# Dilated and memory attention with the values as weights

### What is the reference?

```python
# dilated: 128 queries of one residue class against the previous and the own block of 128 keys
s = einsum('brnqkgd,brnskd->brnkgqs', qs, kb) * HEAD_DIM ** -0.5
s = where(band_ok, s, -inf); m = max(s); e = exp(s - m); l = sum(e)
o = einsum('brnkgqs,brnskd->brnqkgd', e / l, vb); lse = m + log(l)
# memory: 256 keys, no mask
p = softmax(einsum('nthd,nmhd->nhtm', q, mk) * HEAD_DIM ** -0.5)
oc = einsum('nhtm,nmhd->nthd', p, mv)
```

### Which lines change?

The operands of the value product change places: the values of one head are the weights (64 columns), the transposed probabilities stream (128 columns). The two heads of a pair write to the two halves of the output's partitions, and their products alternate. The result in `w_OP` now has the head's dimension on the partitions. ScalarE copies it to a new SBUF buffer `w_oT` (`gather`), and one unit later TensorE transposes it back, three (memory: two) transposes per unit, into a bank of `w_TP`, which the transposes of the probabilities also use in turn; ScalarE then copies it to `w_o` as before (`out`), with a strided view for the dilated units. `w_oT` has two buffers.

```diff
--- before.py
+++ after.py
@@ -516,6 +516,21 @@
     RING = 6
     OUTS = 5
 
+    banks, bank_users = {}, []
+    for u, U in enumerate(units):
+        for i in range(2):
+            banks["turn", u, i] = len(bank_users)
+            bank_users.append(("probs", upto[u] + i + 1))
+        if u >= 2:
+            banks["back", u - 2] = len(bank_users)
+            bank_users.append(("out", u - 1))
+        if U.pairs == 3:
+            banks["turn", u, 2] = len(bank_users)
+            bank_users.append(("probs", upto[u] + 3))
+    for u in range(NU - 2, NU):
+        banks["back", u] = len(bank_users)
+        bank_users.append(("out", u + 1))
+
     def group_of(t):
         return max(g for g in range(GROUPS) if STARTS[g] <= t * P)
 
@@ -536,10 +551,11 @@
         PT = sb("PT", [P, RING, 4, P])
         o = sb("o", [P, OUTS, PW])
         linv = sb("linv", [P, 2, 4])
+        oT = sb("oT", [P, 2, 3, P])
         SC = [[ctx.enter_context(nc.psum_tensor(f"w_SC{a}{s}", [P, 2, 2 * P], F32)) for s in range(2)]
               for a in range(2)]
         TP = [ctx.enter_context(nc.psum_tensor(f"w_TP{i}", [P, 4, P], F32)) for i in range(2)]
-        OP = [ctx.enter_context(nc.psum_tensor(f"w_OP{i}", [P, 8, HD], F32)) for i in range(2)]
+        OP = [ctx.enter_context(nc.psum_tensor(f"w_OP{i}", [P, 4, P], F32)) for i in range(2)]
 
         const_in, c_in = sem("const_in"), sem("c_in")
         keys_in = [sem(f"keys_in{g}") for g in range(GROUPS)]
@@ -547,6 +563,7 @@
         zeroed, gathered, s_ready, s_biased, exp_done, p_turned, pT_ready, pv_done, inverted, o_out = (
             sem(n) for n in ("zeroed", "gathered", "s_ready", "s_biased", "exp_done", "p_turned", "pT_ready", "pv_done",
                              "inverted", "o_out"))
+        oT_ready, turned_back = sem("oT_ready"), sem("turned_back")
         stored = [sem(f"stored{i}") for i in range(OUTS)]
         block = ctx.enter_context(nc.Block())
 
@@ -593,7 +610,7 @@
                 slot = T_CQ + i
                 sp.dma_start(cq[:, i, :].rearrange("p (t c) -> p t c", c=P),
                              qkT[0:SEQ, slot * P:(slot + 1) * P].rearrange("(t p) c -> p t c", p=P)).then_inc(c_in, 16)
-            sp.wait_ge(pv_done, upto[NT])
+            sp.wait_ge(pv_done, 2 * upto[NT])
             dilated_values(2)
 
         @block.gpsimd
@@ -662,33 +679,47 @@
                         pe.matmul(score(i, s)[:, P * U.blocks[0]:2 * P], query, key, start=True, stop=True)\
                             .then_inc(s_ready, 1)
 
+            def bank(*use):
+                m = banks[use]
+                if m >= 2:
+                    who, count = bank_users[m - 2]
+                    pe.wait_ge({"probs": pT_ready, "out": o_out}[who], count)
+                return TP[m % 2]
+
             def turn(u, i):
                 k = upto[u] + i
                 pe.wait_ge(exp_done, 2 * (k + 1))
-                if k >= 2:
-                    pe.wait_ge(pT_ready, k - 1)
+                to = bank("turn", u, i)
                 for b in units[u].blocks:
                     for s in range(2):
-                        mm = pe.transpose(TP[k % 2][:, 2 * b + s, :], S[:, k % RING, s, b * P:(b + 1) * P], ident[:, :])
+                        mm = pe.transpose(to[:, 2 * b + s, :], S[:, k % RING, s, b * P:(b + 1) * P], ident[:, :])
                 mm.then_inc(p_turned, 1)
 
             def values(u, i):
                 U, k = units[u], upto[u] + i
                 pe.wait_ge(pT_ready, k + 1)
                 if i == 0 and u >= 2:
-                    pe.wait_ge(o_out, u - 1)
-                for s in range(2):
-                    for b in U.blocks:
+                    pe.wait_ge(oT_ready, u - 1)
+                for b in U.blocks:
+                    for s in range(2):
                         if U.kind == "C":
                             h = 2 * i + s
                             val = cv[:, b, h * HD:(h + 1) * HD]
                         else:
-                            h = i + 3 * s
                             nb = NT // DILATIONS[U.which]
                             val = v[U.which][:, U.r * nb + U.n + b - 1, s * HD:(s + 1) * HD]
-                        mm = pe.matmul(OP[u % 2][:, h, :], PT[:, k % RING, 2 * b + s, :], val,
+                        mm = pe.matmul(OP[u % 2][s * HD:(s + 1) * HD, i, :], val, PT[:, k % RING, 2 * b + s, :],
                                        start=(b == U.blocks[0]), stop=(b == 1))
-                mm.then_inc(pv_done, 1)
+                        if b == 1:
+                            mm.then_inc(pv_done, 1)
+
+            def turn_back(u):
+
+                pe.wait_ge(oT_ready, u + 1)
+                to = bank("back", u)
+                for i in range(units[u].pairs):
+                    mm = pe.transpose(to[:, i, :], oT[:, u % 2, i, :], ident[:, :])
+                mm.then_inc(turned_back, 1)
 
             def fill():
 
@@ -706,6 +737,8 @@
                     scores(u + 1)
                 for i in range(2):
                     turn(u, i)
+                if u >= 2:
+                    turn_back(u - 2)
                 if u:
                     for i in range(2):
                         values(u - 1, i)
@@ -715,6 +748,8 @@
                     values(u - 1, 2)
             for i in range(units[NU - 1].pairs):
                 values(NU - 1, i)
+            turn_back(NU - 2)
+            turn_back(NU - 1)
 
         @block.vector
         def _(dve):
@@ -736,9 +771,9 @@
                 k = upto[u] + i
                 b0 = 2 * units[u].blocks[0]
                 if k >= RING:
-                    dve.wait_ge(pv_done, k - RING + 1)
+                    dve.wait_ge(pv_done, 2 * (k - RING + 1))
                 dve.wait_ge(p_turned, k + 1)
-                dve.tensor_copy(PT[:, k % RING, b0:4, :], TP[k % 2][:, b0:4, :]).then_inc(pT_ready, 1)
+                dve.tensor_copy(PT[:, k % RING, b0:4, :], TP[banks["turn", u, i] % 2][:, b0:4, :]).then_inc(pT_ready, 1)
 
             dve.wait_ge(const_in, 32)
             dve.wait_ge(zeroed, 1)
@@ -772,16 +807,24 @@
                                    bias=o[:, u % OUTS, 384 + h:385 + h], accum_out=o[:, u % OUTS, 390 + h:391 + h])\
                         .then_inc(exp_done, 1)
 
+            def gather(u):
+                n = units[u].pairs
+                act.wait_ge(pv_done, 2 * upto[u + 1])
+                if u >= 2:
+                    act.wait_ge(turned_back, u - 1)
+                act.activation(oT[:, u % 2, 0:n, :], OP[u % 2][:, 0:n, :], ACT.Copy).then_inc(oT_ready, 1)
+
             def out(u):
-                U = units[u]
-                act.wait_ge(pv_done, upto[u + 1])
+                U, got = units[u], TP[banks["back", u] % 2]
+                act.wait_ge(turned_back, u + 1)
                 if U.kind == "A":
-                    act.activation(o[:, u % OUTS, 0:384], OP[u % 2][:, 0:6, :].rearrange("q h d -> q (h d)"), ACT.Copy)\
-                        .then_inc(o_out, 1)
+                    act.activation(o[:, u % OUTS, 0:384].rearrange("q (s i d) -> q i s d", s=2, d=HD),
+                                   got[:, 0:3, :].rearrange("q i (s d) -> q i s d", s=2), ACT.Copy).then_inc(o_out, 1)
                 else:
                     act.wait_ge(inverted, u - (NU - NT) + 1)
                     for h in range(4):
-                        mm = act.activation(o[:, u % OUTS, h * HD:(h + 1) * HD], OP[u % 2][:, h, :], ACT.Copy,
+                        mm = act.activation(o[:, u % OUTS, h * HD:(h + 1) * HD],
+                                            got[:, h // 2, h % 2 * HD:(h % 2 + 1) * HD], ACT.Copy,
                                             scale=linv[:, u % 2, h:h + 1])
                     mm.then_inc(o_out, 1)
 
@@ -791,8 +834,12 @@
                 if u + 1 < NU:
                     for i in range(units[u + 1].pairs):
                         exps(u + 1, i)
+                if u >= 2:
+                    out(u - 2)
                 if u:
-                    out(u - 1)
+                    gather(u - 1)
+            gather(NU - 1)
+            out(NU - 2)
             out(NU - 1)
```

### What did one profiled run look like?

One profiled execution on the slowest core, in us unless ns is written; L12 is line 12 of the kernel. 1 busy time (PEld: TensorE's weight loads), 2 busy tenths in 40 slices (PEclk: granted clock), 3 DMA queues, 4 the chain that ended last, 5 costly groups with the idle time before them and its releaser, 6 DMA issues. The chain is left out here.

```text
span 5994.1 us, 78080 instructions
## 1 busy us (share of the span) xinstructions
PE 5631.1 (94%) x25717; PEld 3521.3 (59%) x25717; DVE 3295.9 (55%) x9525; ACT 2939.6 (49%) x5968; POOL 110.3 (2%) x190
## 2 busy tenths in 40 slices
PE   9999999999899977899999999999999999896998
PEld 4555555555799954565566666666666667443443
DVE  2111111111576758887888887777777764354554
ACT  1222222222566654566766767776777765121332
POOL 0000000000111100000000000000000000000000
PEclk9999999999999988999999999999999999698999
DMA  4111111111511131111000000000000000314443
GB/s 146 49 60 47 49 60 47 49 60 46 158 54 44 38 111 28 46 31 34 10 13 11 10 7 13 7 7 7 7 7 7 3 5 2 111 55 152 151 156 118
DMA packets 221321, 301.83 MB, mean 50 GB/s; under 512 B 38178, under 2 KB 176994, under 8 KB 220834
## 3 DMA queue, kind: packets, MB, share of 16 engines
q1 hardware_dynamic: 208594, 256.79, 13.5%
q0 software_dynamic: 12368, 40.71, 1.8%
HBM read 189.92 MB, written 120.08 MB: 52 GB/s over the span
## 5 line engine op out<-in xcount | busy, mean ns | idle before, releaser
L429 PE MATMUL t_zp<-t_w,t_xT 128*128 128x456 f32 (+1 forms) x3696 | 1410.5, 541 | 6.1 <-DVE t_w L363 5.3
L1092 PE MATMUL p_IX<-p_ikT,p_iq 128*128 128x512 f32 (+3 forms) x2272 | 1078.2, 581 | 87.8 <-ACT p_relu L1168 87.3
L1119 PEld LDWEIGHTS p_OP<-p_bv,p_PT 128*128 128x128 f32 x6336 | 851.9, 195 | 397.0 <-issue 334.9
L429 PEld LDWEIGHTS t_zp<-t_w,t_xT 128*128 128x128 f32 x3696 | 695.3, 190 | 661.2 <-issue 654.0
L1083 PE MATMUL p_SC<-p_bkT,p_bq 128*128 128x512 f32 (+3 forms) x1728 | 848.1, 573 | 53.0 <-DVE p_mc L1248 49.9
L1119 PE MATMUL p_OP<-p_bv,p_PT 128*128 128x65 f32 x6336 | 819.6, 271 | 22.0 <-ACT p_o L1203 13.8
L1168 ACT ACTIVATE p_relu<-p_IX 128x512 f32<-128x512 f32 (+3 forms) x1136 | 625.5, 566 | 358.7 <-PE p_IX L1092 336.1
L1092 PEld LDWEIGHTS p_IX<-p_ikT,p_iq 128*128 128x128 f32 x2272 | 430.8, 196 | 604.6 <-issue 405.3
L1283 DVE SCALAR_TENSOR_TENSOR p_X<-p_relu,p_iw,p_X 128x1024 f32<-128x1024 f32 (+7 forms) x546 | 608.5, 1115 | 237.8 <-ACT p_relu L1168 231.2
L231 ACT ACTIVATE t_z<-t_zp,t_rstd 128x456 f32<-128x456 f32 (+1 forms) x231 | 146.9, 636 | 1130.6 <-PE t_zp L429 1130.6
L1248 DVE CUSTOM_DVE_ANT_0 p_S<-p_SC,p_bias 128x512 f32<-128x512 f32 (+3 forms) x864 | 552.5, 642 | 254.8 <-PE p_SC L1083 207.7
(11 more groups left out here) (254 smaller groups left out, 5136.8 us busy)
## 6 DMA issues: line engine op xcount, KB each, us to landing
scr_qkT<-t_qT SPq DMA_DIRECT2D x33, 960.0 KB, 3.7
scr_part<-w_o POOLq DMA_DIRECT2D x96, 198.0 KB, 2.2
f_part<-scr_part SPq DMA_DIRECT2D x32, 594.0 KB, 4.8
t_x<-in_x_prompt SPq DMA_DIRECT2D x32, 512.0 KB, 3.7
f_gate<-scr_gate SPq DMA_DIRECT2D x32, 512.0 KB, 7.2
f_x<-in_x_prompt SPq DMA_DIRECT2D x32, 512.0 KB, 3.4
out_y_p<-f_y POOLq DMA_DIRECT2D x32, 512.0 KB, 6.4
p_iq<-scr_qkT SPq DMA_DIRECT2D x120, 128.0 KB, 2.9
```

Of the source, the lines that this page charges most:

```text
L429: mm = pe.matmul(bank(u, p, c)[:, 0:n], xT[:, p, k, :], w[:, k, a:a + n], start=(k == 0), stop=(k == KD - 1))
L1092: pe.matmul(index_bank(index_ring[t, k])[:, 0:w], iq[:, t % 2, h, :], ikT[:, 512 * c:512 * c + w], start=True, stop=True).then_inc(i_ready, 1)
L1119: mm = pe.matmul(OP[n % 2][:, 0:HD + 1], PT[:, m % 2, b, :], bv[:, 4 * g + b, s * (HD + 1):(s + 1) * (HD + 1)], start=(g == 0 and b == 0), ...
```

### How fast was the old version?

| what | value |
|---|---|
| time, median of 3 runs | 5988.29 us (5953.06 to 5989.53) |
| profiled execution, time / span | 5996.06 us / 5994.1 us |
| TensorE busy in the span | 94% |
| VectorE, ScalarE busy | 55%, 49% |
| mean granted TensorE clock | 0.965 of full speed |
| stage touched, by its TensorE records | 1,521 to 2,166 us |

### What was expected?

The prediction took TensorE to set the pace of the dilated and memory attention stage. Gains of 34 us (two-block units) and 12 us (memory units), less 3 us (one-block units), gave 43 us less: 5,945 us, range 5,880 to 6,030.

### Faster or slower?

New time over old: 1.018, so slower.

The changed kernel took 6,063.96 us (median; 6,058.63 to 6,099.09) against 5,970.68 for the kernel before: a ratio of 1.018, 95% interval 1.0148 to 1.0211. It is slower.

The account below looks back on a forecast made before the run.

Parts of the forecast that it names:

- The sum: Dilated and memory attention stage: TensorE's savings and added work per unit, totalled over all units, 43 us less.
- the column halves overlap: Value products: column halves run at the same time, as row halves of the scores do; about 0.066 us a record.
- 0.066 us a value record: Value products on alternating column halves: estimated cost of one record if the halves overlap, against 0.116 us before.
- the 0.131 of a full-height product with 48 weight columns: Nearest existing product, 128 streamed columns: 33.6 us / 256 = 0.131 us a record, taken as cost without overlap.
- The values alone: Value products of a two-block unit: 24 records at 0.050 us less each, 1.2 us saved.
- The changes between full and half array: TensorE in a two-block unit: two more changes of array form, adding some 0.4 us.
- 0.45 us less: Two-block dilated unit: values' saving less transposes back (0.35) and array changes; 34 us over 75 units.
- 0.15 more for a one-block unit: One-block dilated units: each loses 0.15 us, 3 us over 21 units.
- 0.37 less for a memory unit: Memory units: 0.8 - 0.23 - 0.2 = 0.37 us gained each, 12 us over 32 units.
- The forecast of 43 us less: Whole kernel: 34 us and 12 us gained, 3 us lost, giving 43 us less.
- ScalarE has room: ScalarE's extra copy, about 0.49 us a unit on top of 3.7, stays below TensorE's new 5.3.
- The rival named for slower: Value products: column halves run one after the other, 0.131 us a record, near 6,115 us; slower by over 1%: 0.20.

### Why was the prediction wrong?

The forecast was 5,945 us, a gain; measured were 6,063.96 us, 1.8% over the kernel before (ratio 1.018, 1.0148 to 1.0211).

**Main cause.** The transposes back were put into the two PSUM banks through which the transposed probabilities pass. The first of them must therefore wait until VectorE has copied the first pair's probabilities out, which VectorE does after four maxima of the next unit. TensorE, which sets the pace of this stage, stands idle for it about 1.15 us in a two-block unit, and its weight loads 155 us over the stage, which grew by 102 us, from 645 to 747. Put into the product's own bank instead, which ScalarE has just emptied, with order and work the same, the stage took 608 us and the kernel 5,926.7 us. The wait alone, put into the kernel before, made that one 3.25% slower (in part by a lower clock, see the last section).

**The step that failed.** The sum listed what TensorE has to do (value products, transposes back, changes of array form) and took the stage to be as long as that work. It put waiting at nothing, and its only ground was that TensorE had been busy for 174.64 of 175 us. That holds for the old order and its old buffers: before, between the transposes of the first two pairs and the products of the previous unit, nothing needed what VectorE was about to do, and VectorE could be late for free. The change put a use of the scarce banks just there. The diff showed it: the new list of bank users gives the transposes back the bank that the first pair's probabilities had two uses earlier, and sets a wait for VectorE's copy in front of them. That wait, 1.15 us in a two-block unit, is what the sum lacked.

**Right: the column halves overlap.** The forecast took 0.066 us a value record, half of the 0.131 of a full-height product with 48 weight columns. Sixteen weight loads went by in 0.85 us, 0.053 each, and a group of sixteen with the change back to the full array behind it in 1.03 us. The 0.131 was too long: two of the sixteen groups that it averages ran in stretches of a lower clock (3.35 and 2.99 us, against 1.95 for the others), and it counts the end of each group's last record. At a granted clock of 1.00, sixteen of these records, which do not alternate between halves, and the next record started 1.78 us apart (5265.46 to 5267.24 in the kernel before), 0.111 us a record; half of that is 0.056, and alternating halves took 0.053. The Trainium skill, "TensorEngine Tiling (Array Packing)", section Tiling Modes, says that different tiles can execute weight loads and matmuls in parallel; the trace agrees, with 0.064 us a record even when the change of form behind them is counted in (1.03 / 16), against 0.116 for the old one.

**Right in sum, by luck: the size of the rest.** Two terms were off and cancelled. The values alone save 24 x (0.116 - 0.053) = 1.5 us a two-block unit rather than 1.2. The changes between full and half array were counted as two more and put at 0.4 us. There are three more: each of the two groups of value products in a dilated unit has a change on either side, and of these four only the last, to the scores, had been one before. The timeline has 0.17 us of idle loads in four places of a two-block unit where that of the kernel before lists none, 0.68 us. The Trainium skill says in the same section that a change of tiling mode drains TensorE; these gaps agree with it. In all, 0.45 us less was forecast for a two-block unit, 0.15 more for a one-block unit and 0.37 less for a memory unit. In the kernel with the bank of its own they were 0.49 less (5.25 against 5.74), 0.18 more (3.74 against 3.56) and 0.21 less (3.61 against 3.82). That is 75 x 0.49 - 21 x 0.18 + 32 x 0.21 = 40 us less; its stage was 37 us shorter, and its time 32 (5,926.7 against 5,958.9 for the kernel before beside it). The forecast of 43 us less was thus near the change without the wait.

**Right in the main: ScalarE has room.** With the product's own bank and all copies kept, TensorE waited for ScalarE's new copy 1.1 us in the whole stage. Its weight loads did stand idle 25.6 us, in 94 places, ahead of transposes of probabilities until a ScalarE exponential had ended: 0.27 us on average, of which 0.17 is the gap that stands at a change of form anyway. ScalarE can thus have cost some 10 us (an estimate), not the 102 by which the stage grew.

**The rival named for slower** was that the column halves run one after the other, at 6,115 us. The time did end on that side, by chance: the halves did overlap, and the rival that belonged there was the wait on VectorE's copy.

### What carries over to other kernels?

An engine that is busy all the time shows only that its present order never waits; a new use of a shared buffer has to be followed back to the instruction that frees the buffer, and to what stands ahead of that instruction on its own engine. Where a step moves into a rotation of two banks, look for a bank that has just been emptied: here the product's own bank, already read by ScalarE, was worth 137 us against the shared one (6,063.96 to 5,926.7). Where there is none, move the step behind work that needs none of the shared banks (here the values: 109 us).

### What did the runs show of the hardware that was not expected?

Two kernels with waits of much the same length kept different clocks. With the wait added to the kernel before, the granted clock fell to 0.91 and then 0.85 of full speed late in the stage (means of stretches at 2.4 and at 1.2 GHz), and in places sixteen value records took 3.26 us instead of 2.00. In the changed kernel, TensorE was idle for more of the time (busy 78.73 of 110 us in the memory units, against 163.75 of 198), and the granted clock there was 1.00. Units with the wait and at full clock account for 75 x 1.06 + 32 x 1.58 + 21 x 0.8, or some 147 us (an estimate from the units' lengths with and without the wait), of the 179 that its stage grew; the other 32 or so go with the lower clock. Why one kept the clock and the other did not stays open; no run was made for it.

Entering or leaving the form with 64-column halves left TensorE's weight loads idle for 0.17 us each time. The step from scores on row halves to full transposes left them idle for 0.23 us in a two-block dilated unit, in the kernels before and after alike, and 0.33 in a memory unit; it has no one price.
